# Two linear products of a transformer block in seven products of halves each

### What is the reference?

```python
# first block, mixer: xbc, q, k, z, v come from one product with w_in
xbc = jax.nn.silu(causal_depthwise_conv(xbc, conv_w, conv_b))
decay_in = jnp.exp(jnp.where(tril, a_cum[..., :, None] - a_cum[..., None, :], -jnp.inf))
y_diag = jnp.einsum('bclgn,bcsgn,bcgrls,bcsgrp->bclgrp', Cc, Bc, decay_in, X)
...
# second block, mixer
h = rmsnorm_2(x, norm_mix_g[i])
z = jnp.einsum('bsd,dc->bsc', h, w_in[i])
uv = jax.nn.gelu(z[..., :o1])
z_u, z_v = uv[..., :GMLP_WIDTH], uv[..., GMLP_WIDTH:]      # u: 1024 columns
q = z[..., o1:o1 + FOX_WIDTH]                              # 16 heads of 64
k = z[..., o1 + FOX_WIDTH:o1 + 2 * FOX_WIDTH]
a = gmlp_spatial_gating(z_u, z_v, ln_g[i], ln_b[i], w_s[i], b_s[i])
b = forgetting_attention(q, k, v, f_logit, b_f[i])         # heads 0-7, then 8-15
```

### Which lines change?

The products u and qk2b are each computed as seven products of halves: activations in quarters of 512 features by 256 tokens, weights in quarters of 512 features by 512 columns, so that each product is 48 matmuls of 256 columns on one strip. Four of the seven take differences of the quarters of the activations; both stages use the same four. The differences are made in place in an f32 copy of the activations, which goes out to a scratch tensor (high part), has the low part added by an accumulating transfer, and comes back into x's place during zv. Four of the seven weight strips of each stage are sums of quarters: SyncE's queue copies a quarter into pre behind the strips 5 to 12 (in xbc, qk and z), and GpSimd issues accumulating transfers onto them, ahead of its first decay mask. Eight of the fourteen strips are loaded into three staging buffers of their own and split from there. The results are put together from PSUM and from copies by VectorE and ScalarE, and scaled by the inverse root mean square at the end; the spatial products g are issued one after each product of qk2b (two after the last).

```diff
--- before.py
+++ after.py
...
-PHASES += [("qk2a", 4), ("v2a", 2), ("zv", 4), ("u", 4), ("qk2b", 4), ("v2b", 2), ("gate_b", 4), ("gate_a", 4)]
+PHASES += [("qk2a", 4), ("v2a", 2), ("zv", 4), ("u", 7), ("qk2b", 7), ("v2b", 2), ("gate_b", 4), ("gate_a", 4)]
...
+U_COPY_STRIP = 5
+U_HIGH = {1: (0, 0), 2: (1, 1), 4: (1, 0), 6: (0, 1)}
+U_QUAD = [(0, 0), (1, 0), (0, 0), (0, 1), (1, 1), (1, 1), (0, 1)]
+U_SUM = {1: 1, 2: 2, 4: 3, 6: 4}
+U_SOURCE = [(0, 0), 0, 2, (1, 0), 1, 3, (1, 1)]
+U_BANK = [2, 0, 6, 2, 6, 0, 6]
...
+LINEAR = ["u", "qk2b"]
+U_STRIPS = {FIRST[name] + i: (2 + f, i) for f, name in enumerate(LINEAR) for i in range(7)}
+STAGED = {s: n for n, s in enumerate([FIRST["u"] + i for i in (3, 4, 5, 6)] + [FIRST["qk2b"] + i for i in (0, 2, 4, 6)])}
+STAGE_OF = [0, 1, 2, 0, 2, 2, 2, 2]
+STAGE_FREE = {3: 0, 4: 2, 5: 4, 6: 5, 7: 6}
...
+        u_stage = [sb(f"u_stage{j}", [P, KT, STRIP], at=at) for j, at in enumerate((work, work + 2048, work + 12800))]
+        a_kept = nc.dram_tensor("a_kept", (P, KT, T), F32, kind="Internal").ap()
+        u_sum_lo = sb("u_sum_lo", [P, KT, T], F32R, at=place["x"])
+        u_first = [sb(f"u_first{f}", [P, W4, T // 2], at=at) for f, at in enumerate((B_HI, work + 15872))]
+        u_seventh = sb("u_seventh", [P, W4, T // 2], at=B_HI + 2048)
+        u_diff = [sb(f"u_diff{h}", [P, 2, T // 2], at=B_HI + 1024 + 2048 * h) for h in range(2)]
...
+                if s in U_STRIPS:
+                    f, i = U_STRIPS[s]
+                    source = pre[U_SOURCE[i], f] if isinstance(U_SOURCE[i], int) else fold_part(f, U_SOURCE[i])
+                else:
+                    source = d["strips"][STRIP_AT[s]]
+                if s in STAGED:
+                    n = STAGED[s]
+                    if n == 0:
+                        sp_eng.wait_ge(pv_done, 2 * 2 * HEADS8)
+                    elif n in STAGE_FREE:
+                        sp_eng.wait_ge(*low_ready(next(at for at, m in STAGED.items() if m == (0 if n == 3 else STAGE_FREE[n]))))
+                    sp_eng.dma_start(flat(staged_at(s)), source).then_inc(u_loaded[n % 3], 16)
+                    continue
                 if s >= W_SLOTS:
                     sp_eng.wait_ge(unit_done, 2 * (s - W_SLOTS) + 2)
-                sp_eng.dma_start(w_raw[j].rearrange("p k n -> p (k n)"), d["strips"][STRIP_AT[s]]).then_inc(raw_loaded[j], 16)
+                if s == FIRST["u"]:
+                    sp_eng.wait_ge(summed, SUMMED0)
+                sp_eng.dma_start(flat(w_raw[j]), source).then_inc(raw_loaded[j], 16)
+                if 0 <= s - U_COPY_STRIP < 2 * len(PRE_SUMS):
+                    f, kind = 2 + (s - U_COPY_STRIP) // 4, (s - U_COPY_STRIP) % 4
+                    sp_eng.dma_start(pre[kind, f], fold_part(f, PRE_SUMS[kind])).then_inc(copied[f - 2], 16)
+                if s == FIRST["zv"] + 2:
+                    sp_eng.wait_ge(spilled, 32)
+                    sp_eng.wait_ge(summed, SUMMED_RAW)
+                    sp_eng.dma_start(x, a_kept).then_inc(x_loaded[0], 16)
+                if s == FIRST["qk2a"] + 2:
+                    sp_eng.wait_ge(NORMS["mix2"]["hi"], KT)
+                    sp_eng.dma_start(a_kept, a_hi.bitcast(F32)).then_inc(x_loaded[0], 16)
...
             pool.memset(w16, 0.0).then_inc(w16_ready, 1)
+            for n, f in enumerate((2, 3)):
+                pool.wait_ge(copied[n], 16 * (4, 5)[n])
+                for kind, other in enumerate((fold_part(f, (1, 1)), fold_part(f, (0, 1)), pre[0, f], pre[2, f])):
+                    if kind >= 2:
+                        pool.wait_ge(summed, 16 * (4 * n + kind))
+                    pool.dma_start(pre[kind, f], other, accum_op=ALU.add, max_dma_last_dim=8192).then_inc(summed, 16)
             for c in range(TT):
...
+            pool.wait_ge(x_loaded[0], 48)
+            pool.wait_ge(NORMS["mix2"]["lo"], KT)
+            for half in (slice(0, W4), slice(W4, KT)):
+                pool.dma_start(by_columns_of(a_kept[:, half, :]), by_columns_of(a_lo[:, half, :].bitcast(F32)),
+                               accum_op=ALU.add).then_inc(summed, 16)
...
+            def linear(f, after):
+                for i in range(7):
+                    s = FIRST[LINEAR[f]] + i
+                    slot = s % W_SLOTS
+                    if i in U_SUM:
+                        hi, lo = quad(b_lo, *U_HIGH[i]), quad(u_sum_lo, *U_QUAD[i])
+                    else:
+                        hi, lo = quad(a_hi, *U_QUAD[i]), quad(a_lo, *U_QUAD[i])
+                    pe.wait_ge(strip_split, s + 1)
+                    if i in U_SUM and f == 0:
+                        pe.wait_ge(four_lo, U_SUM[i])
                     for h in range(2):
-                        last = mm(bank[4 + h][:, :], ones, ws_t[:, 4 * h:4 * h + 4, :].rearrange("p g t -> p (g t)"),
-                                  start=True, stop=True)
-                    last.then_inc(spatial_done, 1)
-            stream("u", feature_k, A, after=after_u)
+                        linear_bank(f, i, h)
+                        for e in range(2):
+                            ps = bank[U_BANK[i] + h][:, e * (T // 2):(e + 1) * (T // 2)]
+                            cols = slice((2 * h + e) * P, (2 * h + e + 1) * P)
+                            for k in range(W4):
+                                mm(ps, w_hi4[slot][:, k, cols], hi[:, k, :], start=(e == 0 and k == 0 and i < 3), stop=False, skip_group_check=True)
+                                mm(ps, w_hi4[slot][:, k, cols], lo[:, k, :], start=False, stop=False, skip_group_check=True)
+                                last = mm(ps, w_lo4[slot][:, k, cols], hi[:, k, :], start=False, stop=(k == W4 - 1), skip_group_check=True)
+                        last.then_inc(unit_done, 1)
+                    after(i)
+            linear(0, lambda i: shift_sums() if i == 0 else None)
...
+            def u_sum_high(n):
+                i = (1, 2, 4, 6)[n]
+                if n == 0:
+                    act.wait_ge(scored, TILE0["2a"] + TILES)
+                    act.wait_ge(u_sum, U_SUM0 + 4)
+                run(quad(b_lo, *U_HIGH[i]), quad(x, *U_QUAD[i]), ACT.Copy).then_inc(four_hi, 1)
+            def split_high(s):
+                act.wait_ge(u_loaded[STAGED[s] % 3], staged_count(s))
+                act.wait_ge(unit_done, 2 * (s - W_SLOTS) + 2)
+                run(w_hi[s % W_SLOTS], staged_at(s), ACT.Copy).then_inc(hi_split, 1)
+            def u_keep(f, buf, i):
+                for h in range(2):
+                    act.wait_ge(unit_done, 2 * (FIRST[LINEAR[f]] + i) + h + 1)
+                    run(buf[:, 2 * h:2 * h + 2, :], bank[U_BANK[i] + h][:, :].rearrange("p (e t) -> p e t", e=2),
+                        ACT.Copy).then_inc(u_snapped, 1)
...
+            split_high(FIRST["u"] + 3)
+            u_keep(0, u_first[0], 0)
             act.wait_ge(ln_step, 1)
             for t in range(TT):
                 if t >= 2:
                     act.wait_ge(ln_sq, t - 1)
                 run(sq_wide[t % 2], zv_tok[:, t * D:(t + 1) * D], ACT.Square, bias=stats[:, 1, t:t + 1],
                     accum_out=stats[:, 0, 4 + t:5 + t]).then_inc(ln_sq, 1)
+            split_high(FIRST["u"] + 4)
             act.wait_ge(ln_step, 2)
             run(stats[:, 2, 0:4], stats[:, 1, 4:8], ACT.Sqrt).then_inc(ln_std, 1)
-            hi(FIRST["u"] + 3)
-            for m in range(KT):
-                act.wait_ge(dve_evac, EVAC0["u"] + m + 1)
-                ut = u_t[:, m * T:(m + 1) * T]
-                run(ut, ut, ACT.Gelu_apprx_tanh).then_inc(ug, 1)
-                if m in (4, 6):
-                    hi(FIRST["u"] + m // 2 + 2)
-            for i in range(4):
-                hi(FIRST["qk2b"] + i + 2)
+            split_high(FIRST["u"] + 5)
+            u_keep(0, u_seventh, 1)
+            split_high(FIRST["u"] + 6)
+            split_high(FIRST["u"] + 7)
+            act.wait_ge(dve_evac, EVAC0["u"] + 4)
+            u_gelu(0, 0)
+            act.wait_ge(u_step, U_STEP0 + 2)
+            u_gelu(1, 1)
+            act.wait_ge(u_step, U_STEP0 + 3)
+            u_gelu(1, 0)
+            hi(FIRST["u"] + 8)
+            split_high(FIRST["qk2b"] + 2)
+            act.wait_ge(u_step, U_STEP0 + 4)
+            u_gelu(0, 1)
+            hi(FIRST["qk2b"] + 3)
+            u_keep(1, u_first[1], 0)
+            split_high(FIRST["qk2b"] + 4)
+            u_keep(1, u_seventh, 1)
+            hi(FIRST["qk2b"] + 5)
+            split_high(FIRST["qk2b"] + 6)
+            hi(FIRST["qk2b"] + 7)
+            hi(FIRST["qk2b"] + 8)
...
+            def u_sums(n):
+                a11, a12, a21, a22 = (quad(x, *q) for q in ((0, 0), (0, 1), (1, 0), (1, 1)))
+                if n == 0:
+                    dve.wait_ge(x_loaded[0], 64)
+                else:
+                    dve.wait_ge(u_sum, U_SUM0 + n)
+                dst, one, two = ((a22, a21, a22), (a21, a11, a21), (a11, a11, a22), (a12, a12, a11))[n]
+                v.tensor_tensor(dst, one, two, ALU.subtract).then_inc(u_sum, 1)
+            def u_sum_low(n):
```

(154 more changed lines are left out.)

75 lines of the change are left out of this document (44 added, 31 removed).

### What does the profiler show before the change?

The page is one execution under the profiler, slowest core; times in us unless marked ns, Lnnn a source line. Parts: engine busy times, 40 slices in busy tenths (PEclk is TensorE's granted clock), DMA queues, the critical chain, the costliest instruction groups (busy, mean ns, idle before and its releaser), DMA issues.

```text
span 1599.1 us, 21106 instructions
## 1 busy us (share of the span) xinstructions
PE 1581.6 (99%) x8475; PEld 1313.5 (82%) x8475; DVE 1116.8 (70%) x1512; ACT 731.3 (46%) x1027; POOL 195.3 (12%) x271
## 2 busy tenths in 40 slices
PE   9999999999999999999999999999999999999998
PEld 7877777888888888887788887899888888888888
DVE  7756788669383865657744568578777866878857
ACT  6524575545252524414662155554353433443544
POOL 0001045100000000024600256000000000000000
PEclk9999999999999999999999999999999999999999
DMA  5223354265757556731122221244448347344221
GB/s 192 80 106 126 122 202 158 80 211 132 237 132 236 132 156 161 210 132 57 49 105 80 80 79 53 106 158 159 158 158 263 106 132 244 98 145 158 106 106 54
DMA packets 35312, 218.24 MB, mean 136 GB/s; under 512 B 4688, under 2 KB 7184, under 8 KB 11664
## 3 DMA queue, kind: packets, MB, share of 16 engines
q1 hardware_dynamic: 26320, 174.88, 29.7%
q0 software_dynamic: 4032, 29.36, 9.4%
q10 hardware_dynamic: 4864, 12.66, 2.2%
HBM read 210.57 MB, written 23.10 MB: 146 GB/s over the span
## 4 chain that ended last, share of the span: by engine, by line
PE 83%; DVE 8%; ACT 3%; issue 3%; POOL 1%; DMA 1%; SPq 0%; DVEq 0%; ACTq 0%; POOLq 0%
PE bank L871 17%; PE bank L873 17%; PE bank L872 17%; PE bank L1293 3%; PE bank L1295 3%; PE bank L1294 3%; PE bank L919 2%; PE bank L921 2%; PE bank L920 2%; PE bank L1417 2%; PE bank L1416 2%; PE bank L1415 2%; DMA w_raw<-in_strips 1%; PE bank L1104 1%; DVE w_lo L2608 1%
## 5 line engine op out<-in xcount | busy, mean ns | idle before, releaser
L871 PE MATMUL bank<-a_hi,w_hi 128*128 128x512 f32 x1096 | 432.0, 394 | 0.6 <-DVE x L2272 0.6
L873 PE MATMUL bank<-a_hi,w_lo 128*128 128x512 f32 x1096 | 427.1, 390 | 0.0
L872 PE MATMUL bank<-a_lo,w_hi 128*128 128x512 f32 x1096 | 426.8, 389 | 0.0
L873 PEld LDWEIGHTS bank<-a_hi,w_lo 128*128 128x128 f32 x1096 | 205.7, 188 | 43.5
L871 PEld LDWEIGHTS bank<-a_hi,w_hi 128*128 128x128 f32 x1096 | 205.9, 188 | 42.9 <-issue 2.3
L872 PEld LDWEIGHTS bank<-a_lo,w_hi 128*128 128x128 f32 x1096 | 205.9, 188 | 40.7 <-issue 0.2
L1542 ACT ACTIVATE w_hi<-w_raw 128x2048 fp32r<-128x2048 f32 x86 | 164.1, 1908 | 155.2 <-DMA w_raw<-in_strips 153.2
L2193 DVE TENSOR_TENSOR w_lo<-w_raw,w_hi 128x2048 fp32r<-128x2048 f32 x84 | 192.9, 2298 | 56.2 <-ACT w_hi L1542 56.1
L1293 PE MATMUL bank<-w_hi,t_hi 128*128 128x512 f32 x280 | 109.3, 390 | 0.1
L1295 PE MATMUL bank<-w_hi,t_lo 128*128 128x512 f32 x280 | 109.0, 389 | 0.0
L1294 PE MATMUL bank<-w_lo,t_hi 128*128 128x512 f32 x280 | 109.0, 389 | 0.0
(11 more groups left out here) (412 smaller groups left out, 3051.7 us busy)
## 6 DMA issues: line engine op xcount, KB each, us to landing
w_raw<-in_strips SPq DMA_DIRECT2D x99, 1024.0 KB, 4.8
a_part<-in_parts SPq DMA_DIRECT2D x25, 1024.0 KB, 7.0
a_part<-in_parts POOLq DMA_DIRECT2D x20, 1024.0 KB, 9.4
fold_raw<-pre SPq DMA_DIRECT2D x8, 1024.0 KB, 4.8
fold_raw<-in_parts SPq DMA_DIRECT2D x6, 1024.0 KB, 4.8
spare<-in_parts SPq DMA_DIRECT2D x5, 1024.0 KB, 15.9
spare<-in_strips SPq DMA_DIRECT2D x5, 1024.0 KB, 4.9
seg_in<-cum_kept ACTq DMA_DIRECT2D x16, 256.0 KB, 3.4
```

The source lines that it names most:

```text
L871: mm(ps[:, :], w_hi[slot][:, k, cols], hi[:, k, :], start=(k == 0), stop=False)
L872: mm(ps[:, :], w_hi[slot][:, k, cols], lo[:, k, :], start=False, stop=False)
L873: return mm(ps[:, :], w_lo[slot][:, k, cols], hi[:, k, :], start=False, stop=(k == kt - 1))
```

### How fast was the old version?

| | |
|---|---|
| time, median of 3 runs | 1600.75 us |
| the profiled execution: its own time | 1600.93 us |
| its span in the profile | 1599.1 us |
| TensorE busy (PE) | 1581.6 us, 99% |
| VectorE busy (DVE) | 1116.8 us, 70% |
| ScalarE busy (ACT) | 731.3 us, 46% |
| GpSimd busy (POOL) | 195.3 us, 12% |
| chain that ended last, by engine | PE 83%, DVE 8%, ACT 3%, issue 3%, POOL 1%, DMA 1% |
| mean rate of the DMA engines | 136 GB/s |

### What was predicted before the run?

TensorE was taken to set the time, full everywhere. From 1600.75 us: minus 6.6 for matmuls, plus 1.5 of waits, plus 31 of stall at the decays gave 1626.7, predicted as 1627 us, range 1614 to 1639.

### Faster or slower?

Run time went up by 2.0%.

The changed kernel takes 1632.71 us (median of 4 runs, 1630.09 to 1633.04) against 1600.68 us of the kernel before on the same chip: ratio 1.0197, 95% interval 1.0184 to 1.021, slower by 32.0 us. The spans of the two profiles differ by the same: 1631.1 and 1599.1 us.

The account below looks back on a forecast made before the run.

Parts of the forecast that it names:

- the saving in matmuls: Linear u and second query-key product: each swaps 192 matmuls of 512 columns for 336 of 256, saving 6.6 us together.
- new waits: Extra splits, copies and sums on ScalarE and VectorE, order tight at the sixth and seventh product: 1.5 us added.
- GpSimd would be free at 160 us: Before the first decay mask: GpSimd blocks on the last copy and dependent accumulating transfers, 128.2 + 9 + 11 + 10 + 2 us.
- TensorE would start on the decays near 165 to 166 us and lose about 31 us: First product with decays, before at 135.01 us: TensorE, in order, stands still about 31 us and nothing gives it back.
- the step of the sum: The +31 us in the forecast's sum, for TensorE standing still before its first product with the decays.
- a wait alone makes the loss, and that without it 1595.5 us are left: Opposite case at the decays: sums land before masks need them, only the matmul saving stays, 1595.5 us; chance of faster 0.06.

### Why was the prediction right, and where its terms were off?

The forecast was 1627 us, slower, with a range of 1614 to 1639; measured were 1632.7 us, against 1600.7 us before. It named the main cause, and the cause is shown: GpSimd issues the accumulating transfers ahead of its first decay mask and waits for them one after another, TensorE needs the decays and takes its instructions in order. The first mask began at 158.61 instead of 124.17 us, and TensorE stood still for 29.15 us. With the copies and sums alone put into the kernel before, it took 1636.66 us (35.7 us more). With them left out of the changed kernel, it took 1596.38 us (4.1 us less than before). The two shares add up: +35.7 and -4.1 make +31.6, measured +32.0.

- That the saving in matmuls is small: right. The forecast took 6.6 us for both stages, less 1.5 us of new waits, 5.1 us net. Its own numbers give more: 192 matmuls at 0.227 us are 43.6 us and 336 at 0.119 us are 40.0 us, so 7.2 us for both stages and not 6.6. The measured distance was 0.120 us, which gives 3.3 us a stage, and the waits were 1.15 and 0.31 us, as assumed. Net it was 4.1 us, so the term was 1 us too large. The query-key stage gave 3.4 us (47.3 us, before 50.7). Stage u gave only 1.0 us (44.4 us, before 45.4): besides the two waits there are small gaps where the products change, such as 5.87 us from the start of the second product to the third, for 48 matmuls of 0.120 us = 5.76.
- That GpSimd would be free at 160 us: right. The forecast had the last copy landing at 137 us, then 11 us for two transfers together, 10 for the third, 2 for the issues. The trace has 136.96 us, 12.09 us, about 7.9 us, and the first mask at 158.61 us; that it comes so close is in part luck, as the two together were slower and the third was faster than forecast. Moving the last transfer alone behind the first chunk's masks took 7.7 us off the time. The Trainium skill, in "DMA: Bandwidth & Descriptors", section "Anatomy of one DMA", says that DMA engines do not wait on semaphores and that any such wait sits on the issuing sequencer before dispatch; the trace agrees, with GpSimd idle for 11.25 and 7.13 us ahead of transfers while masks stood behind them.
- That TensorE would start on the decays near 165 to 166 us and lose about 31 us: right in kind, 5 us too small. It started at 163.76 us, 28.75 us late, 2 us less than forecast, and this first wait is all that the step of the sum was made of. What it lacked came after. The second half of the first chunk was 4.8 us later still, as its mask inputs landed in 7.82 us beside an accumulating transfer, where 3.5 us was the median before. And 2.7 us more were gone by the second chunk, a stretch that TensorE began at half clock (granted clock 0.50 to 175 us, 1.00 from 178 us). The sum is 36.2 us.
- That a wait alone makes the loss, and that without it 1595.5 us are left: wrong. With the last four transfers moved behind the masks of the second to fourth chunk, GpSimd waited for none of them, and the kernel still took 1607.2 us. That is 6.2 us more than the kernel before, and 10.3 us more than without copies and sums. The copies by themselves cost nothing (1600.46 against 1600.5 us), so the loss needs the accumulating transfers. The traces show two places. The 32 KB store on which the mask inputs depend kept the loads back for 7.2 us with an accumulating transfer, a strip and a copy in flight; with strip and copy it was 3.9 us, and 1.6 us before. And a strip took 10.4 us to land beside the moved transfers, before 5.9 us. But the loads that came late behind the store took 8.2 us beside a strip and a copy, when no accumulating transfer was left in flight, so what each kind of transfer costs here is not separated. The Trainium skill, in the same page's section "Issuing engines are not separate DMA queues", says that transfers started by different engines run on the same 16 DMA engines and interleave; the trace agrees, with ScalarE's mask inputs landing in 7.82 us beside a transfer of GpSimd's.
- The half clock was no term of the forecast. Ahead of the run with TensorE kept busy I put it at 4.9 us. With 126 matmuls filling the wait the time was 1633.43 us, no less. In the rows only 1.5 us were gained, because the next wait, for the mask's last quarter, covers most of the slow work.

What stays open: what accumulating transfers cost without copies beside them, and how much of the 10.3 us of traffic is also contained in the 36.2 us of the changed kernel, where much of the traffic runs while all engines stand still anyway.

### What carries over to other kernels?

An accumulating transfer is cheap to issue (0.81 us here) and expensive to wait for (12 us for two together, 8 us for one). A chain of them that depend on each other belongs behind everything that its issuing engine owes to others, or the whole chain becomes a stall of the engine that is full. Look up the first instruction behind the new ones on each engine and the time at which somebody needs it; here two rows of the trace of before told it (the mask at 124.17 us, TensorE's use of it at 135.01 us), and it decided the sign. Then look at what small transfers with a deadline share the DMA engines with the new bulk, since moving the wait away does not take away the traffic: with four of the eight moved, the kernel was still 6.2 us slower than before.

### What was not expected of the hardware?

- Accumulating transfers load the DMA engines far more than their rate shows: 1.03 busy share at 206 GB/s with two in flight and 0.79 at 160 GB/s with mostly one, while a copy beside a strip load ran at 419 GB/s with a share of 1.06. A 32 KB store landed in 1.6 us beside a strip load, in 3.9 us with a copy as well, and in 6.7 us with an accumulating transfer on top.
- 256-column matmuls of this type (fp32r operands) start every 0.120 us and 512-column ones every 0.227 us, so two halves take 0.240 us: seven products of halves, 48 matmuls of 256 columns each, save 3.3 of 43.6 us (7.5%), and not an eighth.
- With the 29 us wait filled with matmuls the granted clock was 1.00 in it (150 to 160 us). Behind the next wait, of 4.38 us, the work ran at 0.50 again (171.9 to 175 us), and the time did not fall.
